# Seven of 13 cache copies asked for earlier: three in the latent prompt attention, four at the end of the latent sample attention

**Trace summary.** One profiled execution on the slowest core, in us unless ns is written; L12 is line 12 of the kernel. 1 busy time (PEld: TensorE's weight loads), 2 busy tenths in 40 slices (PEclk: granted clock), 3 DMA queues, 4 the chain that ended last, 5 costly groups with the idle time before them and its releaser, 6 DMA issues. The chain is left out here.

```text
span 2810.0 us, 40221 instructions
## 1 busy us (share of the span) xinstructions
PE 2600.5 (93%) x16081; PEld 2159.8 (77%) x16081; DVE 1425.7 (51%) x3377; ACT 345.2 (12%) x1006; POOL 670.3 (24%) x676
## 2 busy tenths in 40 slices
PE   6799996699799999999999999898999999999997
PEld 4364463345479999999999957364999999999997
DVE  1230011020349997995555222212699799955553
ACT  2221021001211112110000010110211121100000
POOL 0154100000002333444333100000033244443330
PEclk8699997699999999999999999999999999999999
DMA  6498968997934998999999897569079999999995
GB/s 232 134 361 236 337 247 335 397 347 284 363 132 174 379 377 307 350 363 348 409 409 409 320 340 289 205 243 401 22 289 380 332 331 353 337 404 409 409 409 197
DMA packets 245800, 885.36 MB, mean 315 GB/s; under 512 B 27642, under 2 KB 34970, under 8 KB 234815
## 3 DMA queue, kind: packets, MB, share of 16 engines
q1 hardware_dynamic: 161566, 591.37, 56.2%
q0 software_dynamic: 84048, 291.41, 27.6%
HBM read 863.33 MB, written 109.08 MB: 346 GB/s over the span
## 5 line engine op out<-in xcount | busy, mean ns | idle before, releaser
L2811 PE MATMUL ps<-xT,front 128*128 128x192 f32 x4096 | 686.5, 327 | 7.0 <-DMA front<-in_peer_uT 5.5
L2811 PEld LDWEIGHTS ps<-xT,front 128*128 128x128 f32 x4096 | 663.8, 191 | 11.9 <-DMA front<-in_peer_uT 8.9
L2837 PE MATMUL ps<-p1e_S,p_qT 128*128 128x192 f32 x2048 | 337.1, 327 | 5.8 <-DMA p_qT<-in_peer_v 5.7
L2837 PE MATMUL ps<-p0e_S,p_qT 128*128 128x192 f32 x2048 | 336.6, 327 | 4.8 <-DMA p_qT<-in_peer_v 4.8
L2837 PEld LDWEIGHTS ps<-p1e_S,p_qT 128*128 128x128 f32 x2048 | 332.4, 190 | 10.2 <-DMA p_qT<-in_peer_v 10.2
L2837 PEld LDWEIGHTS ps<-p0e_S,p_qT 128*128 128x128 f32 x2048 | 332.5, 190 | 8.7 <-DMA p_qT<-in_peer_v 8.7
L2589 DVE CUSTOM_DVE_ANT_0 front<-front,x_tok 128x1024 f32<-128x1024 f32 x256 | 310.1, 1220 | 7.5 <-DMA front<-in_peer_u,p0e_expert 2.7
L2490 POOL DMA_INDIRECT front<-in_peer_u,p1e_expert x128 | 153.1, 1196 | 386.5 <-DVE p1e_dots L2589 204.5
L2490 POOL DMA_INDIRECT front<-in_peer_u,p0e_expert x128 | 153.1, 1196 | 386.5 <-DVE p0e_dots L2589 204.8
L2600 DVE SCALAR_TENSOR_TENSOR h_tok<-front,p0e_dots,h_tok 128x1024 f32<-128x1024 f32 x127 | 163.1, 1284 | 142.2 <-DMA front<-in_peer_v,p0e_expert 141.2
L2600 DVE SCALAR_TENSOR_TENSOR h_tok<-front,p1e_dots,h_tok 128x1024 f32<-128x1024 f32 x127 | 163.1, 1285 | 141.6 <-DMA front<-in_peer_v,p1e_expert 140.4
(11 more groups left out here) (467 smaller groups left out, 2976.1 us busy)
## 6 DMA issues: line engine op xcount, KB each, us to landing
front<-in_peer_uT SPq DMA_DIRECT2D x256, 512.0 KB, 6.9
p_qT<-in_peer_v SPq DMA_DIRECT2D x256, 512.0 KB, 7.3
out_swa_sample<-in_cache_swa_w SPq DMA_DIRECT2D x32, 2040.0 KB, 21.2
e_ring<-in_swa_kT SPq DMA_DIRECT2D x16, 1024.0 KB, 9.1
e_arena<-in_swa_v SPq DMA_DIRECT2D x16, 1024.0 KB, 14.1
out_swa_sample<-in_cache_swa_w SPq DMA_DIRECT2D x8, 2016.0 KB, 28.5
e_ring<-in_mla_pages SPq DMA_DIRECT2D x56, 272.0 KB, 3.8
e_ring<-in_attn_w_in SPq DMA_DIRECT2D x6, 2048.0 KB, 35.9
```

The costliest lines, as they stand in the source:

```text
L2811: mm = pe.matmul(k.ps[:, SB[i % len(SB)], 0:TD], ur[:, i % NU, c, :], k.xT[:, c, D0:T], start=(c == 0), stop=(c == KC - 1))
L2837: mm = pe.matmul(k.ps[:, c // 2, c % 2 * TD:(c % 2 + 1) * TD], vr[:, i % NV, c * P:(c + 1) * P], S[:, i, :], start=False, stop=(i == STEPS ...
```

**Timings so far.**

| what | from the profile |
|---|---|
| TensorE busy / VectorE busy | 2600.5 us (93%) / 1425.7 us (51%) |
| latent prompt attention, 83 to 124 us | granted clock 0.50, DMA share 0.32, 100 GB/s |
| latent sample attention, 124 to 200 us | granted clock 0.95, DMA share 0.91, 325 GB/s |
| `win`, 246 to 266 us | granted clock 1.00, DMA share 1.18, 255 GB/s |
| first chunk of `win` (2048 KB), asked for at 222.89 us | 7.8 us from issue to landing |
| all six such chunks | median 35.9 us from issue to landing |
| the 2016 KB copies | median 28.5 us from issue to landing |

**Computes.**

```python
kv_all = rows if mla_past is None else jnp.concatenate([mla_past, rows], axis=1)   # latent attention, paged cache
...
qkv = swa_qkv.reshape(B, S, 3, N_SWA_GROUPS, SWA_HEADS_PER_GROUP, SWA_HEAD_DIM)
for g, (win, dil) in enumerate(SWA_GROUPS):            # windows 128, 512, 2048
    kv_new = qkv[:, :, 1:, g]
    kv_g = jnp.concatenate([prefix, kv_new], axis=1)   # prefix: the cached window
    new_bufs.append(kv_g[:, -win:])                    # the window moved on by the new tokens
```

**Patch.**

`win` asked for 13 copies (4, 3, 3 and 3, behind its chunks 3, 5, 7 and 9). Now it asks for six (3 and 3, behind chunks 3 and 5). Three are asked for in the latent prompt attention, behind the later pages, and four in the latent sample attention, behind the last pages and ahead of the wait for the first weight chunk of `win`. The order and the number of all copies stay.

```diff
@@ even_mixer
-                ], tables, copies=(0, 0, 0, 4, 0, 3, 0, 3, 0, 3), slots=4,
+                ], tables, copies=(0, 0, 0, 3, 0, 3), slots=4,
@@ mla_prompt
         def _(sp):
             pages.load_later(sp)
+            k.copy_some(sp, 3)
@@ mla_sample
                 load_new(u)
+            k.copy_some(sp, 4)
             sp.wait_ge(v_used, 4 * (DEC_B - 1))
             latent.load_projection(sp)
```

**Predicted.** The prediction took TensorE to bound `win`, so nothing is saved there; the three copies cost nothing and the weight chunk some 4 us, with the gathers' delay inside that wait. Forecast: no measurable change, on its slow side, 2818.5 us, range 2813 to 2827.

**Outcome.** The kernel now needs 0.83% more time.

The kernel became slower: 2836.71 us (median of eight runs, 2834.79 to 2840.13) against 2813.39 us of the kernel before (eight runs, 2809.97 to 2818.34), a ratio of 1.0083, 95% interval [1.0072, 1.0094]. The profiled span is 2834.3 us, against 2810.0 us.

The account below looks back on a forecast made before the run.

Parts of the forecast that it names:

- no gain in the product stage: In `win`: TensorE bounds the stage and the 13 copies hide there, so seven copies fewer save nothing.
- the three copies in the prompt attention: Prompt attention: 6.05 MB, through in about 20 us of a 41 us stretch with DMA engines 32% busy; cost nothing.
- "1 to 2 us" for the gathers: End of sample attention: last page gathers share engines with copies, may delay eighth sample's scores 1 to 2 us, inside the chunk's wait.
- the weight chunk behind the copies: Start of `win`: first chunk queues behind four copies, lands near 238 us instead of 230.7, some 4 us late for TensorE.
- The slower case: Start of `win`: copies at only 255 GB/s (chunk near 243 us) or slow clock; about 2824 us; slower by over 0.2%: 0.42.
- the clock: Start of `win`, within the slower end: TensorE falls to 1.2 GHz after the wait, first matmuls take double; about 2824 us.
- the 2.3 MB of pages: End of sample attention: page parts still on their way at 203.7 us, about 2.3 MB, counted ahead of copies and chunk.

**Why the prediction was wrong.**

**The cause.** The change is slower because its four early copies (2016 KB each, device memory to device memory, 8.26 MB together) keep the DMA engines busy while TensorE still wants two things from them: the last pages of the latent sample attention, which GpSimd gathers row by row, and after these the first weight chunk of `win`. In the changed kernel the gathers come last: TensorE waits 19.4 us for the eighth sample's second block of scores. With the four copies early and the three not, the kernel took 2837.55 us; with the three early and the four not, 2812.39 us, against 2813.38 us before. Taking this one wait away does not bring the time back. With the four copies asked for only once the gathers had landed, the kernel took 2834.46 us, and with them cut into rows of 2 KB, 2833.8 us (its kernel before: 2814.37 us); the scores then waited for nothing, but TensorE waited 18.1 and 17.5 us for the weight chunk. The kernel before left the DMA engines free for only about 12 us at this place (share 0.02 from 212 to 224 us), and the four copies, once alone, ran for 26.4 us.

**How it works.** Which transfer comes last is decided by turns. The copies go through the sync engine's queue in packets of 64 KB, the gathers through GpSimd's queue in page rows of 4.4 KB, and the DMA engines take packets of the two queues by turns, whatever their size. From 216 to 236 us the gathers' queue moved 152 packets and the other 138 (88 of them the large ones), but 0.51 MB against 5.68 MB; by equal bytes the 0.51 MB would have been through in some 3 us (1.02 MB at the 309 GB/s of this stretch). The Trainium skill states this rule (page "DMA: Bandwidth & Descriptors", section "Queues, rings and completion order"): a DMA engine goes round the queues that have work, one whole packet at a time. The trace agrees by its counts. It agrees packet by packet too: of the 155 page rows that started from 212 to 236 us, 114 started within 0.03 us of the end of a large packet, where moments picked at random would give a quarter. If the gathers stood behind all bytes asked for before them, most page rows would follow another page row instead. So a gather that landed in about 6 us before now ends about when the copies do.

**Right: no gain in the product stage.** The forecast was that TensorE bounds the matrix product stage (`win`), from which the copies were taken, and that they hide there for nothing. From its first matmul to the first of the next stage it took 396.51 - 233.79 = 162.72 us before and 423.82 - 261.11 = 162.71 us after.

**Right: the three copies in the prompt attention are free.** Alone they gave a ratio of 0.9996 [0.9985, 1.0007].

**Wrong: "1 to 2 us" for the gathers.** This is the step that failed: the last gathers "may hold up the eighth sample's scores by 1 to 2 us". The prediction gave no working for this number, and did not ask how two queues share an engine. By turns of 64 KB against 4.4 KB the term is 19.4 us, and it lies on TensorE's path.

**Mis-sized too: the weight chunk behind the copies.** The sum gave it 4 us, from 12.4 MB at 356 GB/s. In the changed kernel it cost nothing, since the copies were through before the chunk was asked for at 248.53 us. Where the wait for pages was taken away, it came out at 18.1 us (copies after the gathers) and 17.5 us (copies in rows of 2 KB), so the forecast would have been too low even with the gathers on time. Two things were missing. The copies alone moved at 312 GB/s instead of the assumed 356. And the chunk, once it was its turn, shared the engines with the bias rows that GpSimd asks for from about the time when `win` should start: 57.4% to 46.6% from 236 to 250 us with rows of 2 KB, 44.0% to 59.2% from 246 to 250 us with the copies after the gathers. The two terms do not add up: what comes last takes the whole delay. (The forecast also counted the copies as 8.06 MB, with KB of 1000 bytes; they are 8.26.)

**The slower case, wrongly summed.** The prediction's slower case let the copies move at only 255 GB/s and put the chunk at 243 us. That comes out only with the 2.3 MB of pages left out: all 12.4 MB at 255 GB/s take 48.7 us from 203.7 us, so the chunk would land near 252 us and the kernel take about 2832 us. With the copies in rows of 2 KB `win` did start at 250.33 us. That is luck in part, since the rate at fault was another: the copies ran faster than 255 GB/s, and the chunk lost its time beside the bias rows.

**Half foreseen: the clock.** The slower case also named a fall of TensorE to 1.2 GHz after a wait. It came: the mean granted clock was 0.60 from 217 to 237 us, while TensorE stood, and 0.64 from 237 to 243 us, and the 128x512 matmuls of the second block took 1061 ns each instead of 592. A second, short fall came from 251 to 256 us (0.66), where the eighth sample's values took 4.51 us for a group that took 2.84 before; what set it off is not shown. From that block of scores to the start of `win` it took 24.06 us instead of 20.25, so 3.8 us: 2.1 by the first fall and 1.7 by the second.

**The sum.** From the start of the sample attention to `win` it took 128.85 us after (132.26 to 261.11) and 104.88 us before (128.91 to 233.79): 24.0 us more, of which 19.4 are the wait and 3.8 the low clock behind it. The medians differ by 23.3 us. The sample attention began 3.35 us later in the trace after; 2.8 us of that lie ahead of anything the change touches (GpSimd's first memset of the query stage, 53.60 against 56.39 us). At the end of `win` the trace after is 27.3 us behind, at its own end 24.3 us; where the 3 us came back is not shown.

**What to carry to other kernels.**

Ask for a long copy from memory to memory only where neither transfers in small packets nor the next weights are wanted from the same DMA engines before it can be through. Here 8.26 MB in 64 KB packets turned a gather's landing of about 6 us into one of over 25 (last gather asked for at 208.41 us, scores at 237.05), though it went through another queue; and with the gathers out of the way the weights waited instead. Before moving transfers earlier, look at what they hide under now; under a stage that TensorE bounds they were free. A gap in the DMA row has to be as long as the transfer takes, at the rate that its own form reaches (312 GB/s here), and what is asked for next in the same queue counts as part of it. Fewer than four copies at this place were not tried.

**What was not expected of the hardware.**

The shape of a transfer sets how many engines it runs on. Copies with an outer dimension of two kept 13.1% of the 16 engines busy (51 GB/s) and held the sync engine for 119.78 us; the same rows with an outer dimension of 504 ran at 91.5% and 282 GB/s from 212 to 216 us, when nothing else moved. The Trainium skill (page "DMA: Bandwidth & Descriptors", section "Why a DMA increments its semaphore by 16 and not by 1") states that the slowest dimension's size sets the number of engines, the largest up to 16 that divides it. For the two halves the trace agrees: 13.1% is 2.1 of 16. For 504 that number is 14, or 87.5% of 16; the trace comes near it, with 91.5%, and with 14 or 15 packets under way at most moments from 212 to 216 us, against 16 for the copies in 64 KB packets.

A wait of some 20 us cost something afterwards too: the granted clock was still 0.64 on average in the 6 us after it. With the three copies in the prompt attention, on the other hand, six MB at a DMA share of 1.00 (83 to 100 us) left the prompt attention's matmuls as they were (busy 16.92 of 17 us in both).
